# Weights of cross attention loaded during the latent attention, memory weights by converting loads

**Trace summary.** One profiled execution on the slowest core, in us unless ns is written; L12 is line 12 of the kernel. 1 busy time (PEld: TensorE's weight loads), 2 busy tenths in 40 slices (PEclk: granted clock), 3 DMA queues, 4 the chain that ended last, 5 costly groups with the idle time before them and its releaser, 6 DMA issues.

```text
span 2824.6 us, 45986 instructions; the slowest of 8 cores (2798.2 to 2824.6 us)
## 1 busy us (share of the span) xinstructions
PE 1824.6 (65%) x12561; PEld 1047.7 (37%) x12561; DVE 1191.5 (42%) x3322; ACT 1190.8 (42%) x2425; POOL 888.7 (31%) x986
## 2 busy tenths in 40 slices
PE   0377777777299999994058778668771788878000
PEld 0144333333155555551025445445441344434000
DVE  5266666666332211111136655555653232323334
ACT  0356555655256677770124333333320444434000
POOL 4166566656200000001012232233222344443432
PEclk9998899999599999997579888879885899999555
DMA  4744444443465433324614254245232977887999
GB/s 121 211 95 99 101 100 95 100 99 74 114 168 132 117 98 87 74 63 100 193 56 105 62 119 112 72 101 142 74 97 83 314 275 278 292 297 259 306 321 324
DMA packets 138291, 418.74 MB, mean 148 GB/s; under 512 B 26423, under 2 KB 51639, under 8 KB 132416
## 3 DMA queue, kind: packets, MB, share of 16 engines
q0 software_dynamic: 56000, 185.67, 27.5%
q1 hardware_dynamic: 68224, 179.80, 19.2%
q10 hardware_dynamic: 13824, 50.34, 4.8%
HBM read 446.11 MB, written 184.55 MB: 223 GB/s over the span
## 4 chain that ended last, share of the span: by engine, by line
PE 35%; DMA 18%; DVE 17%; issue 12%; ACT 7%; POOL 6%; POOLq 1%; ACTq 1%; DVEq 1%; SPq 1%; another core or an unknown queue 0%; PEldq 0%
DMA s_xrow<-xs_s,s_xidx 7%; DMA s_y<-ys_s,s_pos 6%; PE bank L996 5%; PE bank L1021 4%; PE bank L982 4%; PE bank L1809 4%; PE bank L983 3%; PE bank L463 3%; PE bank L1408 3%; PE bank L1824 2%; PE bank L1367 2%; DVE s_qc_b L1529 1%; DVE s_sm L1520 1%; DVE s_junk3d L1518 1%; PE bank L1422 1%
## 5 line engine op out<-in xcount | busy, mean ns | idle before, releaser
L1033 ACT ACTIVATE s_PTt<-bank,s_rsk 128x512 bf16<-128x512 f32 (+1 forms) x576 | 354.3, 651 | 155.1 <-DVE s_x2t L1072 79.8
L463 PE MATMUL bank<-s_w_all,s_xT 128*128 128x512 bf16 (+1 forms) x1280 | 323.5, 413 | 26.1 <-ACT s_xT L551 21.4
L996 PE MATMUL bank<-s_Vaug,s_PTt 128*128 128x129 bf16 x2112 | 220.9, 221 | 25.9 <-ACT s_PTt L1033 25.6
L982 PE MATMUL bank<-s_QT,s_KTn 128*128 128x512 bf16 (+1 forms) x576 | 209.6, 364 | 39.9 <-DVE s_KTr L868 39.8
L996 PEld LDWEIGHTS bank<-s_Vaug,s_PTt 128*128 128x128 bf16 x2112 | 162.7, 98 | 146.5 <-issue 41.1
L1809 PE MATMUL bank<-s_wall,s_XsT 128*128 128x512 bf16 x768 | 206.1, 417 | 4.0 <-ACT s_XsT L1835 3.3
L463 PEld LDWEIGHTS bank<-s_w_all,s_xT 128*128 128x128 bf16 x1280 | 131.9, 106 | 202.7 <-issue 98.6
L1907 DVE TENSOR_TENSOR s_hid<-bank,s_sa 128x256 bf16<-128x256 f32 x96 | 40.8, 425 | 303.7 <-ACT s_sa L1840 257.8
L1835 ACT COPY s_XsT<-bank 128x1024 bf16<-128x1024 bf16 x96 | 97.4, 1015 | 151.2 <-PE bank L1801 120.9
L1754 POOL DMA_INDIRECT s_wall<-ewb_all,s_widx x96 | 95.7, 997 | 197.3 <-PE bank L1824 182.1
L1367 PE MATMUL bank<-s_cw_q,s_hcT 128*128 128x512 bf16 x512 | 146.8, 451 | 11.7 <-DVE s_rq L1492 9.6
(11 more groups left out here) (342 smaller groups left out, 4040.7 us busy)
## 6 DMA issues: line engine op xcount, KB each, us to landing
ys_s<-s_yt SPq DMA_DIRECT2D x96, 512.0 KB
s_xt<-x SPq DMA_DIRECT2D x32, 512.0 KB, 3.5
ewb_all<-ew_g POOLq DMA_DIRECT2D x32, 512.0 KB, 7.5
ewb_all<-ew_u POOLq DMA_DIRECT2D x32, 512.0 KB, 7.5
ewb_all<-ew_d POOLq DMA_DIRECT2D x32, 512.0 KB, 7.5
s_x2t<-x SPq DMA_DIRECT2D x32, 512.0 KB, 4.0
x_s<-s_x2t ACTq DMA_DIRECT2D x32, 512.0 KB, 6.9
s_x3t<-x_s SPq DMA_DIRECT2D x32, 512.0 KB, 6.3
```

The source lines that it names most:

```text
L463: mm = pe.matmul(B[key][:, 0:n], lhsT=xT[b][:, c, :], rhs=w_all[:, c, a:a + n], start=(c == 0), stop=(c == 7))
L982: pe.matmul(sv, lhsT=KTn[:, h, ks], rhs=q[:, r0:4, h, :], start=True, stop=False)
L996: mm = pe.matmul(B[key][:, 0:129], lhsT=pt[:, (s - r0) * 128:(s - r0 + 1) * 128], rhs=Vaug[:, j, h, :], start=(j == 0), stop=(j == 4 * i + s))
L1033: act.activation(out=PTt[m % 4][:, 0:n], in_=B[key][:, 0:n], func=AF.Exp, scale=rsk[:, j, h:h + 1]).then_inc(*B.empties(key))
```

**Starting point.**

| | us |
|---|---|
| time, median of 3 runs | 2844.23 (2828.63 to 2942.93) |
| profiled execution, its own time | 2826.16 |
| its span, slowest core | 2824.6 |
| PE busy in it | 1824.6 (65%) |
| VectorE (DVE) busy | 1191.5 (42%) |
| ScalarE (ACT) busy | 1190.8 (42%) |
| GpSimd (POOL) busy | 888.7 (31%) |
| granted PE clock of the cores | 0.847 to 0.855 |

**Reference program.**

```python
def reference(x, mem, positions, ...):
    h = rms_norm(x, attn_norm_g[l])
    c_q, c_kv, k_pe, rq, rk, rv, rg = jnp.split(h @ w_in[l], split_points, axis=-1)
    a_out = mla_group(c_q, c_kv, k_pe, positions, ...)      # latent attention, 4 heads, causal
    r_out = retention_group(rq, rk, rv, rg, positions, ret_gn_g[l])
    x = x + jnp.concatenate([a_out, r_out], axis=-1) @ w_out[l]
    hc = rms_norm(x, cross_norm_g[l])
    m = rms_norm(mem, mem_norm_g[l])                        # 256 memory tokens, 1024 wide
    x = x + memory_cross_attention(hc, m, cross_w_q[l], cross_w_kv[l], ..., cross_w_o[l])
    hm = rms_norm(x, moe_norm_g[l])
    x = x + hierarchical_moe(hm, ...)                       # top-1 group, top-2 expert
    return x

def memory_cross_attention(h, m, w_q, w_kv, q_qk_g, k_qk_g, w_o):
    q = rms_norm((h @ w_q).reshape(B, S, 4, 256), q_qk_g)
    kv = m @ w_kv                                           # w_kv is 1024 x 2048, float32
    k = rms_norm(kv[..., :1024].reshape(B, M, 4, 256), k_qk_g)
    v = kv[..., 1024:].reshape(B, M, 4, 256)
    s = jnp.einsum('bshd,bmhd->bhsm', q, k) * 256 ** -0.5
    p = jax.nn.softmax(s, axis=-1)
    return jnp.einsum('bhsm,bmhd->bshd', p, v).reshape(B, S, 1024) @ w_o
```

**Patch.** The query and output weights of cross attention (`cw_q`, `cw_o`) and the gain `g_cross` get their room ahead of `phase_b`. `cw_q` is loaded and scaled within it, one chunk for each of tiles 0 to 7 (scaled by VectorE two tiles later), `cw_o` by converting loads beside tiles 12 to 19. The four float32 staging buffers lie in the room of `cw_o`. At the entry to `phase_b`, the queries are loaded first, VectorE makes the key tensors first, and the scaling of `w_out` stands at the first output tile, all by VectorE. In `phase3`, `cw_kv` comes by eight converting loads without the gain, which is multiplied into the transposed memory `m_T` in place of a copy; the join ahead of it is gone.

```diff
--- before.py
+++ after.py
@@ -847,22 +847,22 @@
                 w_out = p2("w_out", [128, 8, 1024], BF16)
                 QT = p2("QT", [128, 4, 6, 128], BF16, 2)
                 d_q = sigs.new("q_in", 2)
-                w_ld, wo_ld = sigs.new("gain_ret"), sigs.soft("w_out")
+                w_ld, wo_sc, wo_ld = sigs.new("gain_ret"), sigs.new("w_out_scaled"), sigs.soft("w_out")
                 gn = p2("gn", [128, 4])
-                stage = p2("stage2_", [128, 1024], F32, 4)
-                sp.dma_start(out=gn[:], in_=gn_d[:, :]).then_inc(*w_ld.up(16))
-                act.wait_ge(*w_ld.all())
-                dve.wait_ge(*w_ld.all())
+                stage = [cw_o[:, 2 * c:2 * c + 2, :].rearrange("p a n -> p (a n)").bitcast(F32) for c in range(4)]
+                st_ld = sigs.new("stage_in", 4)
                 for i in range(2):
                     sp.dma_start(out=QT[i][:].rearrange("p t c n -> p t (c n)"), in_=q_d[:, 4 * i:4 * i + 4, :]).then_inc(*d_q[i].up(16))
+                sp.dma_start(out=gn[:], in_=gn_d[:, :]).then_inc(*w_ld.up(16))
+                sp.dma_start(out=g_cross[:], in_=g_cross_d[:, :]).then_inc(*w_ld.up(16))
                 for c in range(4):
-                    pool.dma_start(out=w_out[:, c, :], in_=w_out_d[:, c, :]).then_inc(*wo_ld.up(16))
-                wo_cast = load_scaled([(w_out[:, c, :], w_out_d[:, c, :], gn[:, c - 4:c - 3], 1024) for c in range(4, 8)], stage, "p2")
-
+                    sp.dma_start(out=stage[c], in_=w_out_d[:, 4 + c, :]).then_inc(*st_ld[c].up(16))
 
                 KTo = p2("KTo", [128, S], BF16)
                 kz, ko = sigs.new("zero_over"), sigs.new("rope_parts")
                 pool.memset(KTo[0:64, :], 0.0).then_inc(*kz.up())
+                for c in range(4):
+                    pool.dma_start(out=w_out[:, c, :], in_=w_out_d[:, c, :]).then_inc(*wo_ld.up(16))
                 dve.tensor_copy(out=KTo[64:128, :], in_=KTr[64:128, :]).then_inc(*ko.up())
                 dve.wait_ge(*ko(1))
                 dve.memset(KTr[64:128, :], 0.0).then_inc(*ko.up())
@@ -947,6 +947,13 @@
                         if ev[0] == "out" and ev[2] == 0:
                             if ev[1] + 4 < NT:
                                 load(ev[1] + 4)
+                        elif ev[0] == "out" and ev[2] == 3 and ev[1] < 8:
+                            c = ev[1]
+                            if c < 4:
+                                sp.wait_ge(*wo_sc(c + 1))
+                            else:
+                                sp.wait_ge(*cq_sc(c - 3))
+                            sp.dma_start(out=stage[c % 4], in_=cw_q_d[:, c, :]).then_inc(*st_ld[c % 4].up(16))
                         elif ev[0] == "pv" and ev[2] == 3 and ev[3] == 4 * ev[1] + 3 and ev[1] + 2 < NB:
                             i = ev[1]
                             sp.wait_ge(*B.full(("qk", i, 3, 4 * i + 3)))
@@ -957,6 +964,10 @@
                         if ev[0] == "out" and ev[2] == 3:
                             pool.wait_ge(*B.full(("o1", ev[1])))
                             cast_experts(1)
+                            if 12 <= ev[1] < 20:
+                                c = ev[1] - 12
+                                pool.wait_ge(*cq_sc(8))
+                                pool.dma_start(out=cw_o[:, c, :], in_=cw_o_d[:, c, :]).then_inc(*cwo_ld.up(16))
 
                 def pb_pe():
                     def evacuated(key):
@@ -968,8 +979,7 @@
                     for ev in order:
                         if ev == ("out", 0, 2):
                             pe.wait_ge(*wo_ld.all())
-                            for s in wo_cast:
-                                pe.wait_ge(*s.all())
+                            pe.wait_ge(*wo_sc(4))
                         if ev[0] == "qk":
                             _, i, h, j = ev
                             key, q = ("qk", i, h, j), QT[i % 2]
@@ -1056,6 +1066,16 @@
                             dve.wait_ge(*rcs.all())
                             dve.tensor_scalar(out=a_b[i % 2][:, s, h * 128:(h + 1) * 128], in0=B[key][:, 0:128], scalar1=rcp[i % 2][:, s:s + 1],
                                               scalar2=None, op0=ALU.mult).then_inc(*B.empties(key))
+                        elif ev == ("out", 0, 0):
+                            dve.wait_ge(*w_ld.all())
+                            for c in range(4):
+                                dve.wait_ge(*st_ld[c](16))
+                                dve.tensor_scalar(out=w_out[:, 4 + c, :], in0=stage[c], scalar1=gn[:, c:c + 1], scalar2=None, op0=ALU.mult).then_inc(*wo_sc.up())
+                        elif ev[0] == "out" and ev[2] == 0:
+                            c = ev[1] - 2
+                            if 0 <= c < 8:
+                                dve.wait_ge(*st_ld[c % 4](16 * (c // 4 + 2)))
+                                dve.tensor_scalar(out=cw_q[:, c, :], in0=stage[c % 4], scalar1=g_cross[:, c:c + 1], scalar2=None, op0=ALU.mult).then_inc(*cq_sc.up())
                         elif ev[0] == "out" and ev[2] == 1:
                             t = ev[1]
                             key = ("aoT", t)
@@ -1080,6 +1100,10 @@
 
         tables()
         phase_a()
+        cws = es.enter_context(ExitStack())
+        cw_q, cw_o = (cws.enter_context(nc.sbuf_tensor("s_" + n, [128, 8, 1024], BF16, side="right")) for n in ("cw_q", "cw_o"))
+        g_cross = cws.enter_context(nc.sbuf_tensor("s_g_cross", [128, 8], F32, side="right"))
+        cq_sc, cwo_ld = keep.new("cw_q_scaled"), keep.soft("cw_o")
         phase_b()
         pkv.close()
 
@@ -1105,30 +1129,23 @@
                         return sb(name, shape, dt, stack)
                     return [sb("%s%d" % (name, i), shape, dt, stack) for i in range(n)]
 
-                cw_q, cw_o = p3("cw_q", [128, 8, 1024], BF16), p3("cw_o", [128, 8, 1024], BF16)
                 KcT, Vc = p3("KcT", [128, 4, 2, 256], BF16), p3("Vc", [128, 2, 4, 257], BF16)
                 mg, cqg, ckg = p3("mg", [128, 1024]), p3("cqg", [128, 256]), p3("ckg", [128, 256])
-                stage = p3("stage3_", [128, 1024], F32, 2)
-                g_cross, g_mem = p3("g_cross", [128, 8]), p3("g_mem", [128, 8])
+                g_mem = p3("g_mem", [128, 8])
                 w_rt = p3("w_rt", [128, 8, 36])
 
-                w_ld, wo_ld, vc_mk = sigs.new("small3"), sigs.soft("cw_o"), sigs.new("vc_ones")
+                w_ld, kv_ld, vc_mk = sigs.new("small3"), sigs.soft("cw_kv"), sigs.new("vc_ones")
                 for t_, src in ((b_rt, b_rt_d.partition_broadcast(128)), (mg, mg_d.partition_broadcast(128)), (cqg, cqg_d.partition_broadcast(128)),
-                                (ckg, ckg_d.partition_broadcast(128)), (g_cross, g_cross_d[:, :]), (g_mem, g_mem_d[:, :]), (w_rt, w_rt_d[:, :, :])):
+                                (ckg, ckg_d.partition_broadcast(128)), (g_mem, g_mem_d[:, :]), (w_rt, w_rt_d[:, :, :])):
                     sp.dma_start(out=t_[:], in_=src).then_inc(*w_ld.up(16))
-                pool.memset(Vc[:], 1.0).then_inc(*vc_mk.up())
-                for c in range(8):
-                    pool.dma_start(out=cw_o[:, c, :], in_=cw_o_d[:, c, :]).then_inc(*wo_ld.up(16))
-                act.wait_ge(*w_ld.all())
                 dve.wait_ge(*w_ld.all())
-                load_scaled([(cw_q[:, c, :], cw_q_d[:, c, :], g_cross[:, c:c + 1], 1024) for c in range(8)], stage, "p3")
 
                 with ExitStack() as ms:
                     cw_kv = p3("cw_kv", [128, 8, 2048], BF16, None, ms)
-                    pool.wait_ge(*wo_ld.all())
-                    join()
-                    kv_cast = load_scaled([(cw_kv[:, c, a:a + 1024], cw_kv_d[:, c, a:a + 1024], g_mem[:, c:c + 1], 1024)
-                                           for c in range(8) for a in (0, 1024)], stage, "p3m")
+                    for c in range(8):
+                        pool.dma_start(out=cw_kv[:, c, :], in_=cw_kv_d[:, c, :]).then_inc(*kv_ld.up(16))
+                    pool.memset(Vc[:], 1.0).then_inc(*vc_mk.up())
+                    act.wait_ge(*vc_mk(1))
                     m_f, m_b, m_T = p3("m_f", [128, 1024], F32, None, ms), p3("m_b", [128, 1024], BF16, None, ms), p3("m_T", [128, 8, 128], BF16, None, ms)
                     m_j = p3("m_j", [128, 1024], BF16, None, ms)
                     kc_f, kc_sq = p3("kc_f", [128, 4, 256], F32, None, ms), p3("kc_sq", [128, 4, 256], F32, None, ms)
@@ -1175,7 +1192,7 @@
                             if mt:
                                 dve.wait_ge(*B.full(("mkv", 0, 3)))
                             pv = B[("mT", mt)][:].bitcast(BF16).rearrange("p (c n) -> p c n", n=128)
-                            dve.tensor_copy(out=m_T[:], in_=pv).then_inc(*B.empties(("mT", mt)))
+                            dve.tensor_tensor(out=m_T[:], in0=pv, in1=g_mem[:].unsqueeze(2).broadcast_to([128, 8, 128]), op=ALU.mult).then_inc(*B.empties(("mT", mt)))
                             dve.wait_ge(*B.empty(("mkv", mt, 1)))
                             dve.wait_ge(*kms.all())
```

(5 more changed lines are left out.)

**Forecast.** The prediction took two entries, to latent and to cross attention, as bound by weights, not arithmetic. Its terms 14 + 60 - 3 = 71 us, off 2828.63 to 2844.23 us, gave 2767 us, range 2742 to 2795 us.

**Outcome.** Change in run time: -2.6%.

The changed kernel took 2760.32 us (median of 4 runs, 2759.34 to 2767.52), the kernel before 2840.28 us (median of 4). In some runs of these kernels, one of the four before (2942.93 us) among them, the cores of a die were granted a lower clock and took longer, and the ratios leave those runs out, so they are not quite those of the medians. The ratio is 0.9737, 95% interval 0.9698 to 0.9776, which is 74.7 us less.

What follows compares the result with a forecast made beforehand.

Steps and rivals of the forecast that it cites:

- Entry to latent attention, forecast 17 us: Start of latent attention: VectorE makes key tensors from about 738.8 without waiting for staged `w_out` loads; about 17 us less.
- Three microseconds off because `w_out` might hold the first output product: Latent attention's first output product: `w_out`, now further back, may delay it; perhaps 3 us off the 17, leaving 14.
- Entry to cross attention, forecast 60 us: Before the first memory product: only memory weights remain, 4.19 MB of converting loads, landing at about 1360; 60 us less.
- The memory norm and transposes hide beneath: Entry to cross attention: memory norm and transposes run hidden beneath the memory weights' converting loads; no time of their own charged.
- Work moved into the attention, charged 3 us: Latent attention: eight VectorE scalings, eight staged and eight converting loads, spread over twenty tiles, cost 3 us.
- The strongest way to the other side: Converting loads at half rate on eight cores, attention 10 us longer: gain 32 us, 2806 us; within 2% given 0.24.

**Why the prediction was right.**

The forecast was 71 us less; by the ratio 74.7 us went, and the mean span of the cores fell by 70.0. The main cause is the entry to cross attention: the stretch with no product between the last output product of latent attention and the first memory product fell from 102.6 to 45.3 us. With the query and output weights alone put back there it grew by 34.3 us, with the memory weights alone put back to two staging buffers by 23.5 us; the sum is 57.8, against the 57.3. The second cause is the entry to latent attention, 17.5 us; with its old order alone put back, the first query product of cross attention came 17.7 us later (15.4 against a second run of the changed kernel). That the total fits so closely is in part luck: up to the first query product of cross attention 71.3 us were gone, where errors of 3.5 us upwards in the first entry, 2.7 downwards in the second, 2.0 upwards in the attention and 2.5 downwards behind the second entry cancel. Point by point:

- **Entry to latent attention, forecast 17 us.** Measured 17.5 (761.6 to 744.1, mean of the cores). The forecast had VectorE start at 738.8, the key tensors done at 744 and the queries there by 748, which was to be the first product; the three steps were off and nearly cancelled. VectorE began at the join's end, 736.90 on the slowest core; on the core that the forecast had read the join had ended at 735.02, and 738.8 was only where the chain changed its name. The queries did not end the wait: they were there before the key tensors, which released the first product at 746.36. And the copy of the key tensor's rotary half took 4.66 us and not 1.24. It ran beside GpSimd's memset of the other half (736.97, 3.50 us) and ended 1.1 us after it; in the kernel before, and with the old order put back, it ran with no such neighbour and took 1.24. The Trainium skill, page "SBUF — State Buffer", section "SBUF: two separate sides", says that VectorE and GpSimd share one pair of ports under an exclusive lock, held for a whole instruction. The trace agrees with it: the copy lasted about as long as the memset and itself in turn, 3.50 + 1.24 = 4.74 beside 4.66. On core 4 the turns were swapped, the copy took 1.22 us and the memset 4.60. No run here takes the memset away.
- **Three microseconds off because `w_out` might hold the first output product.** It held nothing: that product came 17.3 us earlier. This term was wrong; 14 should have been 17.
- **Entry to cross attention, forecast 60 us.** Measured 57.3. The forecast put 35 us between the first issue of the memory weights and their landing, at 147 GB/s as written plus 5 us for contention; the trace has 36. Both parts were off and cancelled: the bytes took 24.5 us of all engines (171 GB/s) and not 29, the 2.00 MB of others beside them 8.0 us (21.5% of 37) and not 5, and for the rest the engines were not full.
- **The memory norm and transposes hide beneath.** They did, by little. On core 3 the memory tokens, issued at 1305.67, were first used at 1328.23, and the transposed tensor was written by 1333.99, 2.1 us before the first product at 1336.11; on the eight cores this margin was 0.9 to 2.8 us. The same load took 4.54 us in the kernel before, when one load of weights was still in flight. With half of the weights left out, the entry lost 6.1 us only, and the load of the memory tokens (19.23 us in the chain) ended last. The Trainium skill, page "DMA: Bandwidth & Descriptors", section "SWDGE vs HWDGE vs iDMA", says that loads issued by GpSimd and by the other engines feed different internal queues of a DMA engine, which takes them in turn. The slow load beside a full converting queue fits that, though no run here separates turns from plain sharing of bandwidth.
- **Work moved into the attention, charged 3 us.** It cost 1.0 us there (546.4 to 547.4), which can't be told from nothing: in the six other traces, one of them without the moved loads, the stretch took 546.3 to 549.7. Another 2.5 us came where the forecast had nothing: from first memory product to first query product, 40.8 became 43.3. The gain multiplied into the transposed memory takes 1.23 us where the copy took 0.69, which accounts for 0.5 (the second of the two tiles; the first lies ahead of the mark); the rest of the 2.5 was not traced. It came with the new way of loading the memory weights: the stretch took 42.5 to 43.3 us in all five traces with it and 41.5 and 40.6 in the two with staged, scaled weights.
- **What makes the converting loads faster.** The forecast used them at their own rate and did not say why the staged ones lose. The staged kernel with four buffers in place of two took 52.4 us for the entry, 68.8 with two, and the changed kernel 46.3 beside it. So some 16 us of the memory weights' share are the idle DMA engines of a two-deep staging (busy 0.62 of the stretch, 0.89 with four), and the other 6 are mostly the memory tokens' norm and transposes, 5.5 us that no longer stand behind the weights, and a start 2 us sooner, because the converting loads do not queue behind the small ones. Conversion on the way was not what made it fast: from the first issue to the end of the last scaling the four buffers needed 34.0 us as a mean of the cores, the converting loads 35.1 and 35.4, in two traces of the changed kernel, to the first product that they release.

The strongest way to the other side, converting loads at half the rate with all eight cores at once, did not come: the rate was higher than the one read, 171 GB/s against 147, and the attention grew by 1.0 us, not by 10.

**What to carry to other kernels.**

Weights that a stage waits for at its start are priced by bytes at the rate of full DMA engines only if the queue is deep enough; look at the DMA share of the stretch first. Here it was 0.62 with two staging buffers, and two more buffers gave 16 of the 22 us that the converting loads gave. Moving loads into a stage bound by compute cost little here: 6.3 MB more (4.2 of float32 and 2.1 as converted) cost the attention 1 us. After such a change look at which load ends second: here, with half of the bytes left out, the entry lost 6 us only, because the memory tokens then ended last.

**What was not expected of the hardware.**

- A VectorE copy of 64x4096 bfloat16 took 4.65 us beside a GpSimd memset of 3.50 us, and 1.22 us alone. Which of the two is long is not fixed. In six traces of eight cores the copy starts 0.07 us ahead of the memset; on 43 of these 48 cores the copy was long and the memset 3.50 us, on the other 5 the copy took 1.22 us and the memset 4.60.
- A load of 0.5 MB, 4.54 us when one other load was in flight, took 22 to 26 us to its first use beside converting loads that kept the DMA engines full.
- Staged float32 loads through four buffers were as fast as converting loads for the same weights: 34.0 us from first issue to the end of the last scaling, 277 GB/s in the stretch, against 35.1 us. The changed kernel is ahead because the memory tokens' work lies beside its loads and because these start 2 us sooner.
- The stretch from the last output product of cross attention to the end took 716.2 us in one trace of the changed kernel and 726.2 in another, means of eight cores, with the same instructions.
